# A layer-norm transition in an encoder trunk: POOL's low halves of x ahead of the second weight slot's, eight products moved to the pair's end

### What does this kernel compute?

```python
# layer l:  x <- LN(alpha*x + 0.5*SwiGLU_a(x))
#           x <- LN(alpha*x + Mixer_l(x))     (mLSTM || RG-LRU, then HGRN2 || retention)
#           x <- LN(alpha*x + 0.5*SwiGLU_b(x))
def layer_norm(x, g, b):
    mu = jnp.mean(x, axis=-1, keepdims=True)
    var = jnp.mean(jnp.square(x - mu), axis=-1, keepdims=True)
    return (x - mu) * lax.rsqrt(var + LN_EPS) * g + b

def swiglu_ffn(x, w_in, w_out):
    gate, up = jnp.split(x @ w_in, 2, axis=-1)
    return (jax.nn.silu(gate) * up) @ w_out
```

### What does the change do?

POOL, ahead of the next stage, made for sequence 0 three low tiles of x (after a feed-forward stage) or one (after a mixer) before the second slot's low weights; now it makes all six before. In `pair` the second slot's low weights times `xh` of sequence 0, eight matmuls, move from ahead of sequence 1 to the pair's last loop. One accumulation group then spans both sequences in the second bank, with one `start` flag. DVE's low tiles 4 and 7 of sequence 0 stood after the eight subtractions of sequence 1; now tile 4 stands before them (after a feed-forward stage) or after the fourth (after a mixer), and tile 7 after the fourth.

```diff
@@ gpsimd, at the end of each stage
                 centre(st)
                 if more:
                     if kind == "ffn":
                         lo(KD, Slot(stages[st + 1][1], 0, 2, 0))
-                        low_of_x(st + 1, 0, LOW_POOL[:3])
-                    else:
-                        low_of_x(st + 1, 0, LOW_POOL[:1])
+                    low_of_x(st + 1, 0, LOW_POOL)
                     lo(KD, Slot(stages[st + 1][1], 0, 2, 1))
-                    low_of_x(st + 1, 0, LOW_POOL[3:] if kind == "ffn" else LOW_POOL[1:])
                     low_of_x(st + 1, 1, LOW_POOL)
@@ tensor, pair
                 def mul(z, q, w, x_, k, start=False, stop=False):
                     return pe.matmul(out[z][:, part(q)], w[:, sls[z].par, k * P:(k + 1) * P], x_[:, k, part(q)],
-                                     start=start, stop=stop)
+                                     start=start, stop=stop, skip_group_check=z == 1)
...
                 for k in range(KD - 5, KD - 2):
                     mul(1, 0, wh, xl, k)
-                pe.wait_ge(lo_done, second.n + 3)
-                for k in range(KD):
-                    mul(1, 0, wl, xh, k)
                 for k in range(KD - 2, KD):
                     low_in(0, k)
                     mul(0, 0, wh, xl, k, stop=k == KD - 1)
-                    mul(1, 0, wh, xl, k, stop=k == KD - 1)
+                    mul(1, 0, wh, xl, k)
                 for k in range(KD):
                     high_in(1, k)
...
-                    mul(1, 1, wh, xh, k, start=k == 0)
+                    mul(1, 1, wh, xh, k)
                 for k in range(KD - 2, KD):
                     low_in(1, k)
                     mm = mul(0, 1, wh, xl, k, stop=k == KD - 1)
                 mm.then_inc(w_used, 1)
+                pe.wait_ge(lo_done, second.n + 3)
                 for k in range(KD):
+                    mul(1, 0, wl, xh, k, stop=k == KD - 1)
                     mul(1, 1, wl, xh, k)
                     mm = mul(1, 1, wh, xl, k, stop=k == KD - 1)
                 mm.then_inc(w_used, 1)
@@ vector, layer_norm
                 if ffn_:
                     variance(1)
+                    low(0, LOW_DVE[0])
                 for k in range(KD):
                     sub(1, k)
-                low(0, LOW_DVE[0])
-                low(0, LOW_DVE[1])
+                    if k == 3:
+                        if not ffn_:
+                            low(0, LOW_DVE[0])
+                        low(0, LOW_DVE[1])
                 dve.wait_ge(rstd_done, 2 * (SEQS * ln + 1) + 2)
                 for k in range(KD):
                     tile(1, k)
```

### Where does the old version spend its time?

How to read it: one execution, slowest core, us unless ns; L and a number is a source line. 1 busy time by engine, 2 the same in 40 slices (tenths; PEclk the granted TensorE clock), 3 DMA queues, 4 the chain that set the end, 5 groups by cost and what they waited for, 6 DMA issues and landing times.

```text
span 2587.3 us, 32687 instructions
## 1 busy us (share of the span) xinstructions
PE 2530.2 (98%) x11838; PEld 2089.5 (81%) x11838; DVE 1283.3 (50%) x1519; ACT 902.0 (35%) x1178; POOL 1047.4 (40%) x484
## 2 busy tenths in 40 slices
PE   8999999999999999999999999999999999999998
PEld 7888887776767888888888888888888788788887
DVE  3333357666566433235333245676777566433335
ACT  3223236675232322213222214444544332422222
POOL 6444453221123544445444445333333333544443
PEclk9999999998999999999999999999999999999999
DMA  4222222111112222322222322222222222222222
GB/s 153 97 97 98 101 70 72 64 62 43 47 49 73 82 94 94 108 95 73 98 97 97 102 98 93 74 74 75 73 74 74 69 78 85 78 97 97 98 101 78
DMA packets 63676, 218.75 MB, mean 85 GB/s; under 512 B 10925, under 2 KB 15021, under 8 KB 63457
## 3 DMA queue, kind: packets, MB, share of 16 engines
q1 hardware_dynamic: 63120, 216.03, 24.5%
q0 software_dynamic: 464, 1.45, 0.2%
HBM read 215.36 MB, written 2.10 MB: 84 GB/s over the span
## 4 chain that ended last, share of the span: by engine, by line
PE 85%; DVE 8%; ACT 4%; issue 2%; POOL 1%; DMA 0%; DVEq 0%; POOLq 0%; ACTq 0%; SPq 0%
PE ps L485 24%; PE ps L486 24%; PE ps L487 24%; PE ps L516 2%; PE ps L935 2%; DVE sb_cv L1737 1%; DVE sb_th L1761 1%; DVE sb_lx L1737 1%; DVE sb_rec L1863 1%; ACT sb_th L1295 1%; PE ps L642 1%; PE ps L641 1%; PE ps L640 1%; PE ps L646 1%; DVE sb_x L1659 1%
## 5 line engine op out<-in xcount | busy, mean ns | idle before, releaser
L394 POOL TENSOR_TENSOR sb_wl<-sb_raw,sb_wh 128x1024 fp32r<-128x1024 f32 (+1 forms) x376 | 974.2, 2591 | 1468.9 <-ACT sb_wh L1108 1468.9
L1108 ACT ACTIVATE sb_wh<-sb_raw 128x1024 fp32r<-128x1024 f32 (+1 forms) x376 | 419.4, 1115 | 1326.7 <-PE ps L487 1264.1
L485 PE MATMUL ps<-sb_xh,sb_wh 128*128 128x512 f32 x2096 | 835.2, 398 | 0.9 <-DVE sb_rq L1986 0.5
L487 PE MATMUL ps<-sb_xl,sb_wh 128*128 128x512 f32 x2096 | 820.4, 391 | 0.0
L486 PE MATMUL ps<-sb_xh,sb_wl 128*128 128x512 f32 x2096 | 820.4, 391 | 0.0
L485 PEld LDWEIGHTS ps<-sb_xh,sb_wh 128*128 128x128 f32 x2096 | 396.6, 189 | 89.5 <-issue 4.6
L487 PEld LDWEIGHTS ps<-sb_xl,sb_wh 128*128 128x128 f32 x2096 | 396.0, 189 | 83.9
L486 PEld LDWEIGHTS ps<-sb_xh,sb_wl 128*128 128x128 f32 x2096 | 396.5, 189 | 82.4 <-issue 3.1
L1571 DVE SCALAR_TENSOR_TENSOR sb_hf<-sb_sg,ps 128x512 f32<-128x512 f32 x88 | 60.5, 688 | 589.8 <-PE ps L487 567.1
L485 PE MATMUL ps<-sb_hh,sb_wh 128*128 128x512 f32 x616 | 239.7, 389 | 0.5 <-POOL sb_wl L394 0.5
L487 PE MATMUL ps<-sb_hl,sb_wh 128*128 128x512 f32 x616 | 239.7, 389 | 0.0
(11 more groups left out here) (337 smaller groups left out, 2980.6 us busy)
## 6 DMA issues: line engine op xcount, KB each, us to landing
sb_raw<-w_in SPq DMA_DIRECT2D x176, 512.0 KB, 3.2
sb_raw<-w_out SPq DMA_DIRECT2D x64, 704.0 KB, 4.0
sb_raw<-w_od SPq DMA_DIRECT2D x80, 512.0 KB, 3.2
sb_raw<-w_ev SPq DMA_DIRECT2D x40, 512.0 KB, 3.2
sb_raw<-w_evo SPq DMA_DIRECT2D x8, 512.0 KB, 3.2
sb_raw<-w_odo SPq DMA_DIRECT2D x8, 512.0 KB, 3.2
sb_x<-x_in SPq DMA_DIRECT2D x8, 256.0 KB, 5.7
out<-sb_x SPq DMA_DIRECT2D x16, 128.0 KB, 1.8
```

The lines of the kernel that those rows point to most:

```text
L394: pool.tensor_tensor(wl[:, sl.par, 0:n], raw[:, sl.par, 0:n], wh[:, sl.par, 0:n].bitcast(F32), ALU.subtract).then_inc(lo_done, 1)
L485: pe.matmul(out, w_h, rh(k), start=start and k == 0, stop=False)
L487: mm = pe.matmul(out, w_h, rl(k), start=False, stop=stop and k == kt - 1)
L1108: act.activation(wh[:, sl.par, 0:kt * P], raw[:, sl.par, 0:kt * P], ACT.Copy).then_inc(hi_done, 1)
```

### How long did it take before?

| what | value |
|---|---|
| time, median of 3 | 2589.86 us (2588.8 to 2591.7) |
| profiled execution, its time | 2589.05 us |
| profiled execution, its span | 2587.3 us |
| PE busy | 2530.2 us (98%) |
| DVE busy | 1283.3 us (50%) |
| ACT busy | 902.0 us (35%) |
| POOL busy | 1047.4 us (40%) |
| `pair` on PE (L516), 192 matmuls on xh,wh | 50.5 us busy, 13.9 us idle before them |
| `pair` on PE (L516), 192 matmuls on xl,wh | 53.2 us busy, 9.3 us idle before them |

### Faster or slower?

Change in run time: +0.19%.

The changed kernel took 2593.83 us (median) against 2589.68 us in the same runs of the kernel before: ratio 1.0019, 95% interval 1.0011 to 1.0027, so 4.1 us slower. The prediction, 2599.7 us in a range of 2588.5 to 2605.0, had the direction right and forecast 2.4 times the loss (9.8 against 4.1 us). The profiled execution took 2593.76 us with a span of 2592.0 us, 4.7 us above that of before.

A forecast was written before the change was run, and what follows sets the result against it. At the layer transitions TensorE was taken to bound the kernel, each pair's end waiting for sequence 1's last high half. The terms, 3 x 2.0 + 2 x (0.9 + 1.0) = 9.8 us, gave 2599.7 us, range 2588.5 to 2605.0.

The forecast's parts named there:

- The end of the pair is bound by the last high tile of sequence 1, not by the low tiles: At the five layer transitions: removing low-tile waits, some 2 us each, wouldn't cut the time that much; ACT's last high half binds.
- After a feed-forward stage the products cost nothing on balance, after a mixer 0.9 us: Pair's end, 30 products instead of 22 behind the last high half: 392.93 against 392.96 after feed-forward, 0.9 us later after mixer.
- DVE is blocked for 2.0 us at each feed-forward transition: DVE's low tile 7 beside POOL's second-slot low weights: 2.70 us rather than 0.69, up to 2.0 us, counted whole three times.
- Blocked for half of 2.0 us at the two mixer transitions: The same DVE standing beside POOL's low weights after the two mixers, counted half: 1.0 us at each.

### Why was the prediction right in direction and too large in size?

**The main cause of the 4.1 us.** Two costs of about the same size outweigh a gain: after the two mixers DVE's low tiles stand behind POOL's long subtraction (two tiles take 3.1 us instead of 0.75), and at each transition eight products of 0.12 us have moved behind the last high tile of x. Each was taken away alone and the loss was gone, both were taken away and the kernel was faster than before:

| kernel | time | against 2589.87 us before |
|---|---|---|
| as changed | 2593.83 us | 1.0019 (1.0011 to 1.0027), against 2589.68 us beside it |
| POOL waits for DVE's low tiles after a mixer | 2589.79 us | 0.9996 (0.9987 to 1.0005) |
| the eight products put back ahead of sequence 1 | 2589.54 us | 0.9998 (0.9989 to 1.0007) |
| both | 2586.58 us | 0.9987 (0.9978 to 0.9996) |

So DVE's standing behind POOL after the two mixers costs 4.0 us (2593.83 - 2589.79), or 3.0 us in the other order of TensorE (2589.54 - 2586.58); the products' new place costs 4.3 us (2593.83 - 2589.54) or 3.2 us (2589.79 - 2586.58). The earlier low tiles with neither cost win 3.3 us (interval of the ratio 0.9978 to 0.9996).

**"The end of the pair is bound by the last high tile of sequence 1, not by the low tiles": right.** This was the core of the forecast. TensorE's waits for low tiles vanished as the change meant (POOL's 4.0 us out of the list, DVE's from 5.4 to 0.8 us), and waits for ACT's high tiles grew from 5.4 to 13.1 us at the same transitions. From the last high tile to the pair's end lay 3.62 us after stage 0 and 3.62 us after the second mixer: the 30 products at 0.12 us that were forecast. An engine that is freed of one wait goes on to the next one, and the products behind that one set the end.

**"After a feed-forward stage the products cost nothing on balance, after a mixer 0.9 us": too simple, but near.** With the eight products put back ahead of sequence 1 every pair became 0.9 to 1.2 us shorter, after feed-forward stages too. Against the kernel before, those pairs are 0.4 to 0.6 us shorter with the change as it stands and 1.3 to 1.6 us shorter with the products put back: the change spent two thirds of its gain there. At the first transition that gain would not have lasted: with the products put back TensorE lost 0.9 us just behind the pair, 0.3 us of it in a new wait for ACT's high half of the next weights.

**"DVE is blocked for 2.0 us at each feed-forward transition": wrong, and this is the term that was mis-sized.** It made 6.0 of the 9.8 us, and no such blocking came. The changed kernel's timeline after stage 0, DVE and then POOL:

```profile
379.52 0.42 DVE L1708 TENSOR_TENSOR sb_xl<-sb_x,sb_xh 128x256 fp32r<-128x256 f32 x1
...
381.18 0.42 DVE L1708 TENSOR_TENSOR sb_xl<-sb_x,sb_xh 128x256 fp32r<-128x256 f32 x1
```

```profile
379.53 1.74 POOL L415 TENSOR_TENSOR sb_xl<-sb_x,sb_xh 128x256 fp32r<-128x256 f32 x2 [0.59 <-ACT sb_xh L1194]
381.23 2.61 POOL L394 TENSOR_TENSOR sb_wl<-sb_raw,sb_wh 128x1024 fp32r<-128x1024 f32 x1
```

DVE's tile 7 started at 381.18, POOL's long instruction at 381.23: DVE came 0.05 us earlier and took its 0.42 us undisturbed, in the same way at 379.52 against 379.53. POOL paid instead: its two low tiles took 1.74 us, where two back to back elsewhere in this kernel took 1.42 us. The forecast took it that POOL's long instruction had begun by then. It began later: POOL's last two tiles ahead of it had waited 0.59 us for ACT and then took 0.32 us longer beside DVE's tile 4. Without these 0.32 us POOL would have come first by some 0.3 us, by an estimate from these times. The lead of 0.05 us was no accident of one transition: it stands after each of the three feed-forward stages, in the changed kernel and in all four kernels of the experiments.

**"Blocked for half of 2.0 us at the two mixer transitions": right in kind, too small.** There it came about in full at both. DVE's two low tiles took 3.11 us instead of 0.75 after the first mixer and 3.08 instead of 0.76 after the second, 2.3 us more each. One of the two instructions took 2.6 us, behind POOL's 2.58 us one:

```profile
L1708 DVE TENSOR_TENSOR sb_xl<-sb_x,sb_xh x24: 416/451/2609, 8.1 to 2224.0; 128x256 fp32r<-128x256 f32 x24
```

(duration in ns, least, median and greatest.) The Trainium skill, "SBUF — State Buffer", section "SBUF: two separate sides", says that the port pair that VectorE and GpSimd share is an exclusive lock, also for a VectorE instruction with two SBUF inputs beside a GpSimd one that reads SBUF: whichever starts first holds it for its whole instruction and the other blocks. The trace agrees in both directions, 2609 ns against 451 for DVE behind POOL and 1.74 us against 1.42 for POOL behind DVE.

**The sum.** With the two blocking terms as they came out, 3 x 0 + 2 x (0.9 + 2.3) = 6.4 us, less the 0.4 to 0.6 us that each of the three feed-forward pairs won, 1.5 us together, gives 4.9 us, against 4.1 us measured. So the forecast's errors partly offset each other, which is luck: 6.0 us that never came and 1.5 us of gain that it put at nothing made it too large, 2.6 us too few after the mixers made it too small. The 0.8 us that is left is placed only roughly. The pair after the second mixer grew by 3.3 us, as the sum has it (3.2), but the one after the first by only 2.0 us: in the kernel before it already took 19.6 us, 1.4 us more than the other, with the clock at its half level in it:

```profile
849.00:853.00 4.00, 2.91 (x13) 2.91 (x14) 3.93 (x12) 2.13 (x5) 1.01 (x2) 0.50 0.00 0
```

Against that, some 0.9 us arose outside the five pairs.

**What was not the cause.** In the changed kernel TensorE stood 6.6 us for ACT's `q_all` inside the first mixer, which it had not before. The mixer took only 0.5 us longer for it (448.55 against 448.05 us). Over 14 us ahead of the first of these waits TensorE had run at a granted clock of 1.00 instead of 0.88 and so came to it 1.7 us earlier; behind it, it was level with the kernel before again (45.30 against 45.24 us after the pair's end).

**What stays open.** The two costs and the gain don't add exactly: 4.0 and 4.3 us taken away alone, 7.2 us together. The trace of the kernel with both edits places the difference mainly in the first mixer, which took 1.8 us longer than in the changed kernel. Half of that is the loss just behind the first pair; what made the other half is not shown.

### What carries over to other kernels?

When a wait in the middle of a chain is removed, look for the operand that arrives last and count the work that a fixed order puts behind it; work moved there lengthens that stretch in full (0.9 to 1.2 us for eight products of 0.12 us here). Then look at what follows: at one of the five places TensorE lost the same time just behind the pair when the eight products were put back. When VectorE and GpSimd both subtract SBUF operands, the order of their starts decides who waits: a short instruction just behind a long one pays for all of it, and a wait that lets the short one go first cost POOL 0.69 us at each of two places and won 4.0 us in all. Who starts first is to be worked out from what stands just ahead on each engine, delays by the other engine included: here 0.05 us decided it, the same way after every feed-forward stage, and a cost counted whole for the other order was 6.0 us too much.

### What did the runs show of the hardware?

TensorE's granted clock went between its two levels (1.2 and 2.4 GHz) at different places from kernel to kernel, and with it the length of a stage scatters for the same instruction order. After the second mixer, the kernel before had a mean granted clock of 0.58 and then 1.00 in successive 4 us stretches. The kernel changed only after feed-forward stages had 0.57, 0.50 and 0.65 with the same order there, and its pair took 20.6 instead of 18.1 us. In the changed kernel with a wait on POOL added the second mixer took 608.0 us instead of 606.4; in its last 8 us the granted clock was 0.79, in the kernel before 1.00. What sets the place is not shown: in the pair after the second mixer TensorE had stood 1.55 us for a high tile and 1.4 us for a low one both in the kernel before and in the one changed after feed-forward stages alone. After the feed-forward stages the change removed the half level: over each of the three pairs the granted clock rose from 0.90 to 1.00. That shortened the pairs by only 0.4 to 0.6 us, since their end waited for the high tiles.
